# Last residual and final norm with tokens on the partitions

**Trace summary.** How to read it: one execution, slowest core, us unless ns; L and a number is a source line. 1 busy time by engine, 2 the same in 40 slices (tenths; PEclk the granted TensorE clock), 3 DMA queues, 4 the chain that set the end, 5 groups by cost and what they waited for, 6 DMA issues and landing times.

```text
span 331.8 us, 4350 instructions; the slowest of 8 cores (324.3 to 331.8 us)
## 1 busy us (share of the span) xinstructions
PE 294.1 (89%) x1338; PEld 143.2 (43%) x1338; DVE 162.7 (49%) x369; ACT 73.3 (22%) x143; POOL 42.2 (13%) x82
## 2 busy tenths in 40 slices
PE   8999986999899968939999999998999998679693
PEld 2333322456534424507672564554544333125362
DVE  4359987899999689342673547224230000000013
ACT  0663442362505410002100004340102003000001
POOL 2530000988100000200030100000000000000000
PEclk9999999799799997985999999999999999956797
DMA  6999999997998999999959889999999999999910
GB/s 142 302 342 344 346 320 332 319 346 234 312 272 271 296 281 326 335 318 339 286 165 270 306 265 322 304 335 332 334 331 323 313 342 330 336 320 320 382 67 32
DMA packets 28319, 97.78 MB, mean 295 GB/s; under 512 B 3285, under 2 KB 4383, under 8 KB 27274
## 3 DMA queue, kind: packets, MB, share of 16 engines
q1 hardware_dynamic: 22610, 81.21, 75.0%
q0 software_dynamic: 3520, 12.85, 12.0%
q10 hardware_dynamic: 2168, 3.46, 3.7%
HBM read 96.72 MB, written 0.26 MB: 292 GB/s over the span
## 4 chain that ended last, share of the span: by engine, by line
PE 33%; DMA 30%; SPq 13%; DVE 12%; issue 7%; ACT 2%; DVEq 1%; ACTq 0%; POOLq 0%
PE bank L1479 16%; DMA slab_pair<-in_mod_late 15%; SPq L544 10%; DMA mod<-in_mod_first 10%; PE bank L1468 9%; DMA slot_rows<-in_w 5%; DVE slab_pair L1056 3%; SPq L552 2%; PE bank L1451 2%; PE bank L1543 1%; PE bank L1553 1%; ACT hkr L754 1%; DVE cx L1149 1%; PE bank L1730 1%; PE bank L1407 1%
## 5 line engine op out<-in xcount | busy, mean ns | idle before, releaser
L1479 PE MATMUL bank<-slot_rows,h 128*64 128x512 f32 x224 | 52.0, 598 | 2.2 <-ACT hkr L754 1.0
L1451 PE MATMUL bank<-slot_values,h 128*128 128x384 f32 x128 | 46.3, 518 | 0.0
L1056 DVE SCALAR_TENSOR_TENSOR slab_pair<-slab_pair,cfb 128x1024 f32<-128x1024 f32 x24 | 28.3, 1221 | 34.7 <-DMA slab_pair<-in_mod_late 34.7
L1468 PE MATMUL bank<-h,slot 128*128 128x512 f32 x80 | 37.2, 620 | 3.1 <-DVE uj L1132 3.1
L1479 PE MATMUL bank<-slot_rows,a 128*64 128x256 f32 x176 | 27.8, 463 | 6.6 <-DMA slot_rows<-in_w 6.6
L1451 PEld LDWEIGHTS bank<-slot_values,h 128*128 128x128 f32 x128 | 25.3, 202 | 18.1 <-issue 4.3
L1479 PEld LDWEIGHTS bank<-slot_rows,h 128*64 128x64 f32 x224 | 16.8, 136 | 33.3 <-issue 33.3
L1468 PEld LDWEIGHTS bank<-h,slot 128*128 128x128 f32 x80 | 15.4, 197 | 23.2 <-issue 23.2
L1426 PE MATMUL bank<-h,slot 128*128 128x512 f32 x48 | 22.5, 605 | 2.3 <-ACT h L707 1.9
L1479 PEld LDWEIGHTS bank<-slot_rows,a 128*64 128x64 f32 x176 | 14.8, 164 | 19.1 <-issue 16.4
L1377 DVE TENSOR_TENSOR atok<-sil,bank 128x512 f32<-128x512 f32 (+1 forms) x3 | 1.9, 643 | 41.0 <-PE bank L1479 41.0
(11 more groups left out here) (265 smaller groups left out, 343.2 us busy)
## 6 DMA issues: line engine op xcount, KB each, us to landing
slot_rows<-in_w SPq DMA_DIRECT2D x54, 512.0 KB, 18.5
slot_rows<-in_w_in SPq DMA_DIRECT2D x24, 512.0 KB, 12.9
slab_pair<-in_mod_late POOLq DMA_DIRECT2D x12, 1024.0 KB, 11.4
mod<-in_mod_first SPq DMA_DIRECT2D x8, 1024.0 KB, 23.7
slot_gate_query<-in_w SPq DMA_DIRECT2D x16, 384.0 KB, 16.3
slab<-in_mod_late SPq DMA_DIRECT2D x8, 512.0 KB, 18.0
slot_rows<-in_up SPq DMA_DIRECT2D x8, 512.0 KB, 12.6
slot_rows<-in_out SPq DMA_DIRECT2D x8, 512.0 KB, 8.9
```

What stands on the lines that cost most here:

```text
L1056: return V.scalar_tensor_tensor(out=src, in0=src, scalar=1.0, in1=cfb[:], op0=ALU.mult, op1=ALU.mult, accum_out=modc[:, i:i + 1])
L1451: ins = mm(ps[step_bank(s)][:, 0:MW], h[:, k, i * P:(i + 1) * P], unit_view(u)[:, k % VK], start=(k == 0), stop=(k == KB - 1))
L1468: ins = mm(ps[step_bank(s)][:], unit_view(u)[:, k], h[:, k], start=(k == 0), stop=(k == KB - 1))
L1479: ins = mm(ps[bank][TOK * e:TOK * e + TOK, 0:n], tokens, unit_view(u)[:, e, c0:c0 + n], start=first, stop=last)
```

**Starting point.**

| what | value |
|---|---|
| time, median of 3 runs (lowest to highest) | 331.87 us (331.5 to 333.35) |
| profiled execution: its own time / span of its slowest core | 333.32 us / 331.8 us |
| spans of the eight cores | 324.3 to 331.8 us |
| PE, DVE, ACT, POOL busy | 89%, 49%, 22%, 13% |
| DMA | 97.78 MB, mean 295 GB/s |
| PE, DMA share of the chain that ended last | 33%, 30% |

**Computes.**

```python
h = _rmsnorm(x, norm2_g[l]) * (1.0 + sc2) + sh2
x = x + g2 * ((jax.nn.silu(h @ w1) * (h @ w3)) @ w2)      # g2: one value per channel, from mod
return _rmsnorm(x, final_g)

def _rmsnorm(x, g):
    return x * lax.rsqrt(jnp.mean(x * x, axis=-1, keepdims=True) + EPS) * g
```

**Patch.** The gate `modc[:, 40:48]` and the gain `final_g`, both one value per channel with channels on the partitions, are turned into tiles with channels along the free axis: GpSimd multiplies the identity by them (`gate_diag`, `gain_diag`) and TensorE multiplies ones by these diagonals. `x1` is turned by eight matmuls with the identity. These matmuls stand in the w2 stage, ahead of blocks 1, 2 and 3, and ScalarE copies the three banks. The residual, the squares and the norm are then computed on 128 x 256 pieces with tokens on the partitions; the square sums come from the accumulators of ScalarE (first half) and VectorE (second half), and one matmul for each half by `pair_sum` adds the two partitions of a token. The last group of w2 begins at block 18, where it began at 16, and a group of two blocks stands before it. The transposes of the w2 product, and the copies ahead of them, are gone. The output is stored as 128 x 512, and the host puts it in order.

```diff
@@ -250,6 +250,9 @@
         mofq = sm("mofq", [MW])
         act_scratch = sm("act_scratch", [1])
+        ssq = sm("token_square_sums", [2])
+        rtok = sm("token_rstd", [1])
+        pair_sum = tpos
         assert small[0] <= 10, small[0]
 
...
@@ -330,10 +333,15 @@
         a = at("a", [P, NF, TOK], F32, 98.5)
 
-        x2 = at("x2", [P, KB, TOK], F32, 154)
-        sq2 = at("sq2", [P, KB, TOK], F32, 156)
-        fin = at("fin", [P, KB, TOK], F32, 158)
-        otok2 = at("otok2", [P, HALF], F32, 14)
+        x1rows = at("x1_rows", [P, HALF], F32, 154)
+        gate_rows = at("gate2_rows", [P, HALF], F32, 156)
+        gain_rows = at("final_gain_rows", [P, HALF], F32, 158)
+        gate_diag = at("gate2_diagonals", [P, KB, P], F32, 20)
+        gain_diag = at("final_gain_diagonals", [P, KB, P], F32, 92)
+        x2rows = at("x2_rows", [P, HALF], F32, 24)
+        sq2rows = at("squared_rows", [P, HALF], F32, 22)
+        x2gain = at("x2_times_gain", [P, HALF], F32, 20)
+        fin = at("fin", [P, HALF], F32, 14)
 
         slots = [at(f"slot{i}", [P, KB, P], F32, kib) for i, kib in enumerate(SLOT_KIB)]
...
@@ -498,7 +507,7 @@
         W1_BANK, W3_BANK, ACT_BANK = (3, 4, 3), (5, 7, 5), (6, 1, 6)
         WARM_BANK = 3
-        W2_BANK, X2_BANK = (0, 4), (1, 7)
+        W2_BANK, X1ROW_BANK, GATE_ROW_BANK, GAIN_ROW_BANK, TOKEN_SUM_BANK = (0, 4), 1, 7, 2, 1
 
 
...
@@ -668,6 +677,20 @@
             gate(1)
             gate(2)
+
+            pool.wait_ge(s_tab, 2)
+            pool.wait_ge(s_ang, 1)
+            for e in range(2):
+                ins = G.tensor_tensor(pair_sum[:, e * TOK:(e + 1) * TOK], ident[:, 0:TOK], ident[:, TOK:P], ALU.add)
+            ins.then_inc(s_diag, 1)
+            pool.wait_ge(s_turn, 4)
+            pool.wait_ge(s_x1, 1)
+            G.tensor_tensor(gate_diag[:], ident.unsqueeze(1).broadcast_to([P, KB, P]), bcast(modc[:, 40:48], P),
+                            ALU.mult).then_inc(s_diag, 1)
+            pool.wait_ge(s_h2, len(H2_PARTS))
+            pool.wait_ge(s_sqs, 1)
+            G.tensor_tensor(gain_diag[:], ident.unsqueeze(1).broadcast_to([P, KB, P]),
+                            bcast(vec[:, V_FG:V_FG + KB], P), ALU.mult).then_inc(s_diag, 1)
 
 
...
@@ -889,17 +912,19 @@
                     act_copy(g - 1)
             A(act_scratch[:], epst[:], ACT.Sqrt)
+            for n, (rows, bank) in enumerate(((x1rows, X1ROW_BANK), (gate_rows, GATE_ROW_BANK),
+                                              (gain_rows, GAIN_ROW_BANK))):
+                act.wait_ge(s_turn, n + 5)
+                A(rows[:], ps[bank][:], ACT.Copy).then_inc(s_rows, 1)
             act_copy(len(FGROUPS) - 1)
-            for half in range(2):
-                cols = slice(half * HALF // 2, (half + 1) * HALF // 2)
-                act.wait_ge(*((w_mm, DONE[("w2", NF - 1)]) if half else (s_quarter, 3)))
-                A(otok2[:, cols], ps[W2_BANK[half]][:, 0:HALF // 2], ACT.Copy).then_inc(s_o2, 1)
-            for half in range(2):
-                act.wait_ge(s_x1, half + 3)
-                A(in_order(sq2, half), in_order(x2, half), ACT.Square).then_inc(s_sq, 1)
+            first = slice(0, HALF // 2)
+            last = slice(HALF // 2, HALF)
+            act.wait_ge(s_x1, 3)
+            A(sq2rows[:, first], x2rows[:, first], ACT.Square, accum_out=ssq[:, 0:1]).then_inc(s_sq, 1)
             act.wait_ge(s_sqs, 2)
-            act.wait_ge(s_h2, len(H2_PARTS))
-            A(rstd[:], ps[SUM_BANK][:, 0:TOK], ACT.Sqrt, bias=epst[:, 0:1], scale=1.0 / D).then_inc(s_std, 1)
+            A(rtok[:], ps[TOKEN_SUM_BANK][:, 0:1], ACT.Sqrt, bias=epst[:, 0:1], scale=1.0 / D).then_inc(s_std, 1)
+            act.wait_ge(s_x1g, 2)
+            A(fin[:, last], x2gain[:, last], ACT.Copy, scale=rtok[:, 0:1]).then_inc(s_fin, 1)
 
 
...
@@ -1377,22 +1402,21 @@
                                 ALU.mult).then_inc(s_act, 1)
 
+            dve.wait_ge(s_rows, 3)
             for half in range(2):
-                dve.wait_ge(s_turn, half + 5)
-                for j in range(2):
-                    for e in range(2):
-                        n = e * (KB // 2) + 2 * half + j
-                        c0 = (2 * j + e) * TOK
-                        ins = V.scalar_tensor_tensor(out=x2[:, n], in0=ps[X2_BANK[half]][:, c0:c0 + TOK],
-                                                     scalar=modc[:, 40 + n:41 + n], in1=x1[:, n], op0=ALU.mult,
-                                                     op1=ALU.add)
-                ins.then_inc(s_x1, 1)
-            dve.wait_ge(s_x1, 4)
-            link(V.tensor_tensor(fin[:], x2[:], bcast(vec[:, V_FG:V_FG + KB], TOK), ALU.mult))
+                cols = slice(half * HALF // 2, (half + 1) * HALF // 2)
+                dve.wait_ge(*((w_mm, DONE[("w2", NF - 1)]) if half else (s_quarter, 3)))
+                link(V.tensor_tensor(x2rows[:, cols], ps[W2_BANK[half]][:, 0:HALF // 2], gate_rows[:, cols], ALU.mult))
+                V.tensor_tensor(x2rows[:, cols], x2rows[:, cols], x1rows[:, cols], ALU.add).then_inc(s_x1, 1)
+                dve.wait_ge(s_x1, half + 3)
+                if half:
+                    V.scalar_tensor_tensor(out=sq2rows[:, cols], in0=x2rows[:, cols], scalar=1.0, in1=x2rows[:, cols],
+                                           op0=ALU.mult, op1=ALU.mult, accum_out=ssq[:, 1:2]).then_inc(s_sq, 1)
+                link(V.tensor_tensor(x2gain[:, cols], x2rows[:, cols], gain_rows[:, cols], ALU.mult))
             dve.wait_ge(s_std, 3)
-            link(V.reciprocal(rstd[:], rstd[:]))
-            V.tensor_tensor(fin[:], fin[:], rstd[:].unsqueeze(1).broadcast_to([P, KB, TOK]), ALU.mult
-                            ).then_inc(s_fin, 2)
+            V.reciprocal(rtok[:], rtok[:]).then_inc(s_x1g, 1)
+            dve.wait_ge(s_x1g, 2)
+            V.tensor_scalar(fin[:, 0:HALF // 2], x2gain[:, 0:HALF // 2], rtok[:, 0:1], None, ALU.mult).then_inc(s_fin, 1)
 
 
...
@@ -1787,16 +1811,41 @@
                     if g and w == "w1":
                         turn_act(g - 1)
+            def x1_to_rows():
+                pe.wait_ge(s_ac, 2)
+                for j in range(KB // 2):
+                    for e in range(2):
+                        ins = mm(ps[X1ROW_BANK][TOK * e:TOK * e + TOK, j * P:(j + 1) * P], x1[:, e * (KB // 2) + j],
+                                 ident, start=True, stop=True)
+                ins.then_inc(s_turn, 1)
+
+            def to_rows(bank, diagonals, ready):
+                pe.wait_ge(s_diag, ready)
+                for e in range(2):
+                    ins = mm(ps[bank][TOK * e:TOK * e + TOK, :], ones[:, 0:TOK],
+                             diagonals[:, e * (KB // 2):(e + 1) * (KB // 2)].rearrange("p k n -> p (k n)"),
+                             start=True, stop=True)
+                ins.then_inc(s_turn, 1)
+
             def act_blocks(f):
                 if f % KB == 0:
                     pe.wait_ge(s_ac, f // KB + 1)
+                if f == 1:
+                    x1_to_rows()
+                if f == 2:
+                    to_rows(GATE_ROW_BANK, gate_diag, 2)
+                if f == 3:
+                    pe.wait_ge(s_std, 2)
+                    to_rows(GAIN_ROW_BANK, gain_diag, 3)
                 if f == KB // 2 + 1:
                     turn_act(len(FGROUPS) - 1)
 
-            by_quarters(W2_BANK, [(a[:, f], ("w2", f)) for f in range(NF)], [0, KB, 2 * KB], act_blocks,
-                        lambda: turn(0, X2_BANK, otok2, s_o2, s_turn))
-            turn(1, X2_BANK, otok2, s_o2, s_turn)
-            square_sums(sq2, 2, 0)
+            by_quarters(W2_BANK, [(a[:, f], ("w2", f)) for f in range(NF)], [0, KB, 2 * KB, NF - 4], act_blocks)
+            pe.wait_ge(s_diag, 1)
+            pe.wait_ge(s_sq, 4)
+            for half in range(2):
+                ins = mm(ps[TOKEN_SUM_BANK][:, 0:1], pair_sum[:], ssq[:, half:half + 1], start=half == 0, stop=half == 1)
+            ins.then_inc(s_sqs, 1)
 
 
...
@@ -1891,7 +1940,7 @@
     t_in = {name: nc.dram_tensor(f"in_{name}", shape, F32, kind="ExternalInput").ap()
             for name, shape in shapes.items()}
-    out = nc.dram_tensor("out_trunk", (P, KB, TOK), F32, kind="ExternalOutput").ap()
+    out = nc.dram_tensor("out_trunk", (P, HALF), F32, kind="ExternalOutput").ap()
     build(nc, t_in, out)
     return nc
...
@@ -1919,5 +1968,6 @@
     out = np.empty((1, L, D), np.float32)
     for c in range(NCORES):
-        out[0, c * TOK:(c + 1) * TOK] = r.results[c]["out_trunk"].transpose(2, 1, 0).reshape(TOK, D)
+        out[0, c * TOK:(c + 1) * TOK] = (
+            r.results[c]["out_trunk"].reshape(2, TOK, HALF).transpose(1, 0, 2).reshape(TOK, D))
     return out
```

More of the change, by code:

```diff
@@ L415, in build @@
         s_ac = sem("act_products_copied")
-        s_o2 = sem("ffn_product_copied")
         s_g = sem("gates_biased")
@@ L459, in build @@
         s_fin = sem("out_ready")
+        s_diag = sem("pair_sum_matrix_then_diagonals_ready")
+        s_rows = sem("rows_copied")
         s_out = sem("out_stored")
```

**Forecast.** The prediction took the kernel's end as bound first by the stream of w2 blocks, then by a serial tail. Savings of 2.5 + 0.6 = 3.1 us off 331.87 gave 328.8 us, range 327.2 to 330.8.

**Effect.** The kernel now needs 1.1% less time.

| | before | changed |
|---|---|---|
| time, median of 5 runs | 332.03 us | 329.34 us |
| lowest | 331.5 us | 328.06 us |
| ratio, 95% interval | | 0.9894 [0.9851, 0.9937] |
| profiled execution: time / span of slowest core | 333.32 / 331.8 us | 329.34 / 327.8 us |
| spans of the eight cores | 324.3 to 331.8 us | 320.3 to 327.8 us |

The kernel is 1.06% faster; 328.8 us was forecast.

A forecast was written before the change was run, and what follows sets the result against it.

The forecast's parts named there:

- the serial tail: Last w2 product to store: forecast to fall from 5.62 us to about 3.1, a saving of 2.5 us.
- the hand-over of the square sums: In the tail: three VectorE operations with gaps, 1.5 us, then two tiny matmuls with the hand-over, 0.5 us.
- Root, reciprocal and last product: End of the tail: 128x1 root 0.3 us, 128x1 reciprocal 0.25, last product in halves on two engines 0.5.
- The end of w2: TensorE's end of w2: gains 0.35 us of idle and the middle transposes, about 0.3 each; 0.6 us sooner.
- The turning of x1, gate and gain: TensorE between w2 blocks 1 and 3: 3.5 to 5 us added, lag absorbed by waits before the last block.
- the way to a slower kernel: Added w2 matmuls cost twice as much, TensorE some 4 us late at last block: 333.0 us; slower by over 0.5%: 0.04.
- GpSimd does slow VectorE at the middle norm: Near the middle norm: GpSimd's diagonals may slow VectorE by some tenths of a us, absorbed by waits for w2 blocks.

**Why the prediction was right, and which terms were mis-sized.**

The forecast was a saving of 3.1 us, to 328.8 us. Measured were 329.34 us against 332.03, 2.7 us less, or 3.2 by the median of the three that count, 328.87 us; the ratio is 0.9894 [0.9851, 0.9937], which is 2.1 to 4.9 us. So the time bears out the sum, and its terms are judged from the traces.

**The main cause is the serial tail.** Behind the last w2 product nothing overlaps, and the stretch from the first operation on that product to the store fell from 5.62 to 3.52 us, 2.10 us, on the slowest core of each kernel. Measured from the end of the last product, 0.1 us earlier, it is 3.62 or 3.63 us on all eight cores of the changed kernel, 3.63 or 3.64 on all eight with the last group of w2 put back to block 16, and 3.62 to 3.71 with constants in place of the turned x1, gate and gain; on the cores of the kernel before it was 5.72 to 6.58 us. With the last group put back to block 16, on another chip, the mean span of the cores was 2.53 us below the kernel before there (325.03 and 327.56), and the time 328.77 us, beside 330.79 and 333.83. With its last group begun at block 18 and nothing else changed, the kernel before kept its tail (5.63 us on a core at the usual clock) and gained nothing that its time shows (331.99 us).

**The tail was forecast at 3.1 us, and took 3.52.** Two thirds of the mis-sizing are the hand-over of the square sums: VectorE's three operations with the step to TensorE, and then the two small matmuls, were put at 1.5 + 0.5 us and took 1.65 + 0.67. The three operations took 0.42 to 0.43 us each, as forecast. The matmuls have one column and still took 0.58 us. Root, reciprocal and last product were put at 1.05 and took 1.20; ScalarE's half of the product took 0.51 us where VectorE's took 0.35, and the store waited for the slower. The saving was therefore 2.1, not 2.5. The Trainium skill, "VectorE: DVE Perf Modes", section "The TRN2 errata — SBUF-src ops pay a fixed extra latency per instruction", states for a float32 tensor_tensor add of N columns (N+151)/0.96 ns. By that, 256 columns take 0.42 us and 512 take 0.69; the trace has 0.42 for the residual add now and 0.69 for the last product before. For this operation, cutting a tile in half saves 0.27 of 0.69 us, not half.

**The end of w2 was forecast 0.6 us sooner; that fits two cores, and not the slowest, nor those that wait for their last block.** The step said that the end comes sooner only by TensorE's 0.35 us of idle before the last block and by the pair of transposes in the middle of the last group. On a core that waits for its last block the stretch from there to the last product went from 3.77 to 2.38 us, 1.39 us less. Of that 0.53 came from the middle transposes that are gone (with the new tail and the last group put back to block 16 it took 3.24 us), and 0.86 from having four blocks left and not six. A core that TensorE bounds since block 15 gains nothing from the new groups, since the same 84 instructions follow, but it has no transposes and no idle among them. The slowest core before took 11.29 us from there, at a mean granted clock of 0.92. Two cores of the changed kernel took 10.50 and 10.55 us at 0.88, about 0.8 us less, near the forecast; a third took 11.00 at 0.84; the slowest took 11.67 at 0.79, 0.4 us more. So there the lower clock took back more than the 0.6 us. The forecast took one core for all eight and left the clock of this stretch out, and cores changed kind: all eight waited for the last block before, four do now. Core 7 of the changed kernel is of the second kind:

```profile
308.68 10.50 PE L1503 MATMUL bank<-slot_rows,a 128*64 128x256 f32 x84 [0.38 <-DMA slot_rows<-in_w]
```

**The turning of x1, gate and gain was forecast to be absorbed, at 3.5 to 5 us of TensorE.** It took 1.09 + 1.08 + 1.08 = 3.25 us, at a granted clock of 1.00, on the slowest core:

```profile
287.04 1.09 PE L1818 MATMUL bank<-const,x 128*64 128x128 f32 x16
...
288.79 1.08 PE L1825 MATMUL bank<-gate_diagonals,ones 128*64 128x512 f32 x4 [0.23 <-DMA slot_rows<-in_w]
...
290.34 1.08 PE L1825 MATMUL bank<-final_gain_diagonals,ones 128*64 128x512 f32 x4
```

Put into the kernel before, with its tail kept, it left the waits for later blocks in place on the two cores at the usual clock, on one of them 1.27, 1.02 and 0.57 us for the last. So the way to a slower kernel, slow added matmuls and TensorE 4 us late at the last block, did not come (the 333.0 us given for it is 0.2 more than 328.8 + 4). One core of the changed kernel did run them slowly, 1.75 + 1.74 + 1.05 = 4.54 us; it still waited 0.79 us for a block soon after, and its span of 324.4 us is 3.4 below the slowest. Whether something is left of the cost is not settled: with constants in place of the turned rows the kernel took 327.80 us, but on another chip than the changed kernel (328.87 us), and the mean spans of the two are 323.5 and 323.7 us.

**GpSimd does slow VectorE at the middle norm, by 0.89 us, and it costs nothing.** Forecast were some tenths, absorbed by the waits for w2 blocks. On the slowest core of the changed kernel:

```profile
242.72 1.90 POOL L688 TENSOR_TENSOR gate_diagonals<-const,modc 128x1024 f32<-128x1024 f32 x1 [18.33 <-PE bank L1744]
...
243.58 1.58 DVE L1385 TENSOR_TENSOR x1g<-x,gs 128x512 f32<-128x512 f32 x1
...
245.74 0.55 DVE L1388 RECIPROCAL rstd<-rstd 128x64 f32<-128x64 f32 x1 [0.58 <-ACT rstd L898]
```

The same product in the kernel before:

```profile
240.15 0.69 DVE L1360 TENSOR_TENSOR x1g<-x,gs 128x512 f32<-128x512 f32 x1
```

VectorE's product took 0.69 us before and 1.58 now; GpSimd ends at 244.62, and 0.54 us later VectorE's product ends. VectorE then still sat 0.58 us for the root, so it is this wait that took it up, long before w2, and the path is not longer: from the second merged transpose to the first FFN product both kernels take 13.62 us (230.06 to 243.68, 233.48 to 247.10). The Trainium skill, "SBUF — State Buffer", section "SBUF: two separate sides", has VectorE operations with two SBUF inputs and GpSimd operations that read SBUF take one port pair as an exclusive lock. By that rule the product waits until GpSimd is done; the trace agrees in the main, as the product ended 0.54 us after GpSimd and takes 0.69 us alone.

**What to carry to other kernels.**

Count what stands behind the last product in operations and hand-overs, not in elements: the layout in which the product already stands saves a copy and a transpose (1.05 us here) and shrinks the norm's statistics to one column (from the start of the reciprocal to the last product 0.66 us before and 0.25 now). Operands that this layout needs can be turned while the weights still stream, if TensorE waits for blocks there. Before an end behind a stream is priced, look at every core: some wait for the last block, others have been behind since an earlier one, and regrouping the work helps only the first kind. For the second kind, read the granted clock of the stretch too: the same 84 instructions took 10.50 us at a mean of 0.88 and 11.67 at 0.79.

**What the runs showed that was not expected.**

- A float32 matmul pair with one column, 128x1, took 0.58 us from first to last of its four instructions, more than half of the 1.08 us of the eight 128x64 instructions that it replaced.
- In w2, after TensorE has waited for several blocks in a row, the granted clock falls to 0.5, the lower of its two levels (1.2 GHz), and four instructions take 1.12 us and not 0.65; core 2 of the kernel before waited 0.53, 1.33 and 0.93 us and was granted 0.50 from 288 to 296 us. The turning put work into these waits: the mean granted clock of the eight cores from 288 to 296 us was 0.63 before, 0.96 in the changed kernel and 0.69, on another chip, in the changed kernel with constants in place of the turned rows. From 304 to 312 us it was 0.91, 0.71 and 0.79, so more than half of this later fall is there without the turning, and its cause is not shown.
- Where such a fall lies matters. On the slowest core of the changed kernel it reached into the stretch in which TensorE was behind: granted 0.50 from 310 to 314 us, against 0.50 from 312 to 314 and 0.92 from 314 to 316 on the slowest core before.
- A VectorE product that starts while GpSimd multiplies took 1.58 us and not 0.69, on each of the eight cores.
